# Moving the gate rows of a two-layer decoder trunk from the MLP stage to the output projection

## What was changed

Six things move. The rows of the MLP gate are loaded one step earlier (steps 8 and 9 in place of 9 and 10); pairs 12 and 13 are reduced among the residuals of the output projection, and pairs 14 and 15 take the places that 12 and 13 had in the MLP. TensorE's wait for `ada_done` in a head moves ahead of the first score. The second unit's low part at the layer boundary (step 24, slot 1) goes from VectorE to GpSimd. The next layer's rows are reduced on every second pair of the loop, two rows at a time, and the last four (pairs 22 and 23) behind the loop.

```diff
--- before.py
+++ after.py
@@ -312,22 +312,20 @@
                 for j in range(SLOTS):
                     load_weight(l, 7, j)
                     load_ada(b0 + (20 + j), j, 2 if j < 2 else SLOTS)
-                load_step(l, 8, 0, 0)
-                for i in range(2):
-                    load_step(l, 9 + i, 4, b0 + (24 + 4 * i))
+                load_step(l, 8, 4, b0 + 24)
+                load_step(l, 9, 4, b0 + 28)
+                load_step(l, 10, 0, 0)
                 with sp.Fori(0, 3) as i:
                     for q in range(4):
-                        def rows():
+                        load_step(l, i * 4 + (11 + q), 0, 0)
+                        if q % 2 == 0:
                             with sp.If(l < DEPTH - 1):
                                 for a in range(2):
-                                    load_ada(b0 + i * 6 + (32 + 2 * q + a), a, 2)
-                        load_step(l, i * 4 + (11 + q), 0, 0)
-                        if q < 2:
-                            rows()
-                        if q == 2:
-                            with sp.If(i < 2):
-                                rows()
+                                    load_ada(b0 + i * 4 + (32 + q + a), a, 2)
                 load_step(l, 23, 0, 0)
+                with sp.If(l < DEPTH - 1):
+                    for a in range(4):
+                        load_ada(b0 + (44 + a), a % 2, 2)
                 with sp.If(l < DEPTH - 1):
                     load_step(l, 24, 0, 0)
 
@@ -569,9 +567,8 @@
                     pe.wait_ge(cur_ready, l * HEADS + h + 1)
                     pe.wait_ge(qk_split, l * HEADS + h + 1)
                     pe.wait_ge(std_ready, l * HEADS + h + 1)
+                    pe.wait_ge(ada_done, l * ADAS + (SLOTS + EARLY))
                     for jt in range(TOKEN_TILES - 1):
-                        if jt == 2:
-                            pe.wait_ge(ada_done, l * ADAS + (SLOTS + EARLY))
                         out = ps[:, S_BANK[jt], S_COL[jt]:S_COL[jt] + T - jt * P]
                         keys, queries = slice(jt * P, (jt + 1) * P), slice(jt * P, T)
                         for i, (k, q) in enumerate(((k_hi, q_hi), (k_hi, q_lo), (k_lo, q_hi))):
@@ -1048,8 +1045,6 @@
                 norm_scale(n, 0)
                 split_lo(l, step, 0)
                 tiles(0, 0, 1)
-                if which == 0:
-                    split_lo(l, step, 1)
                 rest(1)
                 tiles(0, 2, 3, 4)
                 rest(2)
@@ -1279,11 +1274,16 @@
 
                 for j in range(SLOTS):
                     ada_pair(l, 10 + j // 2, FIRST_MODS + 20 + j // 2 * 2, j % 2)
+                def gate_ada(j):
+                    ada_pair(l, 12 + j // 2, M_GATE2 + j // 2 * 2, j % 2, later=True)
+
                 dve.wait_ge(mod_added, l * 24 + 12)
                 for j in range(SLOTS):
                     pe_has(l, U_OUT + j)
                     residual(j, j, M_GATE1)
                     split_lo(l, 7, j)
+                    if j:
+                        gate_ada(j - 1)
 
                 def out_rest(j):
                     pe_has(l, U_OUT + SLOTS + j)
@@ -1292,6 +1292,8 @@
                 for j in range(SLOTS):
                     dve.wait_ge(pe_half, l * 16 + j + 1)
                     residual(SLOTS + j, OUT_BANK[0][j], M_GATE1, HALVES[0])
+                    if j == 0:
+                        gate_ada(3)
                 dve.wait_ge(mod_added, l * 24 + 20)
                 norm_gain(l * 2 + 1, 1, mod[:, M_SC2:M_SC2 + KT], par[:, bass.ds(l * PARAMS + C_G2, KT)])
                 between(l, 8, l * XS + XS_H2, l * 2 + 1, 1, out_rest)
@@ -1384,22 +1386,19 @@
                 u_low(3, 0, 3)
                 t_second()
 
-                gate_pair(12, M_GATE2)
+                gate_pair(14, M_GATE2 + 4)
                 split_lo(l, 10, 0)
                 u_low(4, 0, 4)
                 t_low(T3, 1)
                 split_lo(l, 10, 1)
                 u_low(5, 0, 5)
                 t_low(T2, 2)
-                gate_pair(13, M_GATE2 + 2)
-                dve.wait_ge(mod_added, l * 24 + 22)
+                gate_pair(15, M_GATE2 + 6)
+                dve.wait_ge(mod_added, l * 24 + 24)
                 split_lo(l, 10, 2)
                 split_lo(l, 10, 3)
                 residuals(U_PLAIN, 0)
 
-                gate_pair(14, M_GATE2 + 4)
-                gate_pair(15, M_GATE2 + 6)
-                dve.wait_ge(mod_added, l * 24 + 24)
                 raw_loaded(11)
                 s3_sum()
                 s1_sum()
@@ -1422,14 +1421,9 @@
                             dve.wait_ge(pair_ps, l * (6 * PAIRS) + i * 24 + (6 * q + count))
                         residuals(i * 16 + (U_PAIR - 4 + 4 * q), 1 - q % 2)
                         split_lo(l, step, 3)
-                        def next_rows():
+                        if q % 2 == 0:
                             with dve.If(l < DEPTH - 1):
-                                gate_pair(i * 3 + (16 + q), i * 6 + 2 * q)
-                        if q < 2:
-                            next_rows()
-                        if q == 2:
-                            with dve.If(i < 2):
-                                next_rows()
+                                gate_pair(i * 2 + (16 + q // 2), i * 4 + q)
 
                         def next_early():
                             raw_loaded(step + 1)
@@ -1474,6 +1468,8 @@
                         split_lo(l, step + 1, 2)
 
                 with dve.If(l < DEPTH - 1):
+                    gate_pair(22, 12)
+                    gate_pair(23, 14)
                     dve.wait_ge(mod_added, l * 24 + 32)
                     norm_gain(l * 2 + 2, 0, mod[:, 1:2 * KT:2],
                               par[:, bass.ds(below(l * PARAMS + PARAMS + C_G1, DEPTH * PARAMS, KT), KT)])
@@ -1578,6 +1574,10 @@
                 clear_sum(l * 2 + 2)
                 added = l * SQ + SQ_MIX
                 for s in range(SQ_MLP):
+                    if s == 12:
+                        with pool.If(l < DEPTH - 1):
+                            pool.wait_ge(w_lo_done, l * UNITS + (24 * SLOTS + 2 * SLOTS + 1))
+                            split_lo(l, 24, 1)
                     add_square(l * 2 + 2, added, s, s % 2, HALVES[s // KT])
```

## The program it belongs to

```python
c_act = jax.nn.silu(c)
for l in range(DEPTH):
    mod = (c_act @ w_ada[l] + b_ada[l])[:, None, :]
    sh1, sc1, g1, sh2, sc2, g2 = jnp.split(mod, N_MOD, axis=-1)
    h = rms_norm(x, norm1_g[l]) * (1.0 + sc1) + sh1
    proj = h @ w_in[l]
    cb, cc, cu, q, k, v, gr = jnp.split(proj, IN_SPLITS, axis=-1)
    y_conv = cb * short_conv(cc * cu, conv_w[l])
    ...   # y_ret: retention of q, k, v in 4 heads, normalised, times silu(gr)
    mix = jnp.concatenate([y_conv, y_ret], axis=-1) @ w_out[l]
    x = x + g1 * mix
    h2 = rms_norm(x, norm2_g[l]) * (1.0 + sc2) + sh2
    x = x + g2 * (jnp.square(jax.nn.relu(h2 @ w_up[l])) @ w_down[l])
return rms_norm(x, final_g)
```

## Where the time went without the edit

| | before |
|---|---|
| median of 3 runs (lowest to highest) | 1176.28 us (1174.89 to 1176.74) |
| the profiled execution: its time, its span | 1174.89 us, 1173.1 us |
| granted TensorE clock, mean | 0.989 |
| busy: TensorE, its weight loads, VectorE | 1137.6 us (97%), 1000.3 us (85%), 845.3 us (72%) |
| busy: ScalarE, GpSimd | 558.2 us (48%), 182.1 us (16%) |
| `w_raw` load, 512 KB, issue to landing, median | 3.4 us |
| `ada_raw` load, 512 KB, issue to landing, median | 4.9 us |
| `reduce_ada` on VectorE, mean of one | 1241 ns |

### Its profile

How to read it: one execution, slowest core, us unless ns; L and a number is a source line. 1 busy time by engine, 2 the same in 40 slices (tenths; PEclk the granted TensorE clock), 3 DMA queues, 4 the chain that set the end, 5 groups by cost and what they waited for, 6 DMA issues and landing times.

```text
span 1173.1 us, 19843 instructions
## 1 busy us (share of the span) xinstructions
PE 1137.6 (97%) x6554; PEld 1000.3 (85%) x6554; DVE 845.3 (72%) x1255; ACT 558.2 (48%) x923; POOL 182.1 (16%) x140
## 2 busy tenths in 40 slices
PE   4999999999999999999999999999999999999996
PEld 2788888998798989989987888889978989989896
DVE  6877887577878687686578777776779576675754
ACT  6554444246445454454445545434544464554631
POOL 4385010320000000000215801104000000000003
PEclk7999999999999999999999999999999999999998
DMA  9773334342643343432255433424253233232312
GB/s 354 296 287 144 125 107 144 108 145 90 211 147 121 133 161 125 143 116 98 91 180 221 155 128 125 145 100 133 91 198 121 78 101 114 89 115 82 98 63 73
DMA packets 47076, 163.01 MB, mean 139 GB/s; under 512 B 5536, under 2 KB 7712, under 8 KB 46752
## 3 DMA queue, kind: packets, MB, share of 16 engines
q1 hardware_dynamic: 47008, 162.18, 39.9%
HBM read 160.06 MB, written 2.10 MB: 138 GB/s over the span
## 4 chain that ended last, share of the span: by engine, by line
PE 84%; DVE 5%; issue 4%; DMA 3%; ACT 3%; SPq 1%; POOL 0%; DVEq 0%; ACTq 0%; POOLq 0%
PE ps L347 19%; PE ps L349 19%; PE ps L348 19%; PE ps L500 7%; PE ps L502 7%; PE ps L501 7%; DMA w_raw<-weights 3%; PE ps L593 1%; PE ps L578 1%; PE ps L387 1%; DVE ada_raw L965 1%; PE ps L389 1%; PE ps L388 1%; DVE x L1099 1%; ACT w_hi L672 1%
## 5 line engine op out<-in xcount | busy, mean ns | idle before, releaser
L954 DVE TENSOR_TENSOR w_lo<-w_raw,w_hi 128x1024 fp32r<-128x1024 f32 (+1 forms) x194 | 232.4, 1200 | 203.0 <-ACT w_hi L672 201.9
L672 ACT CAST w_hi<-w_raw 128x1024 fp32r<-128x1024 f32 x196 | 196.0, 1002 | 107.2 <-PE ps L349 70.1
L347 PE MATMUL ps<-h_hi,w_hi 128*128 128x512 f32 (+1 forms) x576 | 213.7, 371 | 3.1 <-DVE w_lo L954 2.4
L347 PE MATMUL ps<-u_hi,w_hi 128*128 128x512 f32 (+1 forms) x576 | 211.7, 368 | 1.6 <-DVE x L1099 1.6
L348 PE MATMUL ps<-u_lo,w_hi 128*128 128x512 f32 (+1 forms) x576 | 210.8, 366 | 0.0
L349 PE MATMUL ps<-h_hi,w_lo 128*128 128x512 f32 (+1 forms) x576 | 210.7, 366 | 0.0
L348 PE MATMUL ps<-h_lo,w_hi 128*128 128x512 f32 (+1 forms) x576 | 210.6, 366 | 0.0
L349 PE MATMUL ps<-u_hi,w_lo 128*128 128x512 f32 (+1 forms) x576 | 210.5, 365 | 0.0
L1518 POOL TENSOR_TENSOR ssum<-ssum,buf_a 128x256 f32<-128x256 f32 (+1 forms) x56 | 50.4, 901 | 782.2 <-ACT buf_a L700 781.3
L1099 DVE SCALAR_TENSOR_TENSOR x<-ps,mod,x 128x512 f32<-128x512 f32 (+1 forms) x168 | 105.5, 668 | 43.7 <-PE ps L349 43.7
L347 PEld LDWEIGHTS ps<-h_hi,w_hi 128*128 128x128 f32 x576 | 108.6, 189 | 21.5 <-DVE w_lo L954 2.8
(11 more groups left out here) (172 smaller groups left out, 2173.3 us busy)
## 6 DMA issues: line engine op xcount, KB each, us to landing
w_raw<-weights SPq DMA_DIRECT2D x200, 512.0 KB, 3.4
ada_raw<-ada SPq DMA_DIRECT2D x80, 512.0 KB, 4.9
arena<-ada SPq DMA_DIRECT2D x16, 512.0 KB, 15.2
x<-xT SPq DMA_DIRECT2D x2, 1024.0 KB, 6.6
tab<-tables SPq DMA_DIRECT2D x2, 1024.0 KB, 14.1
outT<-x SPq DMA_DIRECT2D x8, 256.0 KB, 2.3
tab<-tables SPq DMA_DIRECT2D x1, 512.0 KB, 14.7
ident<-identity SPq DMA_DIRECT2D x1, 64.0 KB, 1.9
```

The source lines that it names most:

```text
L347: nc.tensor.matmul(out, wh, hi, start=first, stop=False, skip_group_check=True)
L672: nc.scalar.copy(w_hi[:, j, cols], w_raw[:, j, cols]).then_inc(w_hi_done, 1)
L954: nc.vector.tensor_tensor(w_lo[:, j, cols], w_raw[:, j, cols], w_hi[:, j, cols].bitcast(F32), ALU.subtract).then_inc(w_lo_done, 1)
```

## Forecast, written ahead of the run

The prediction took TensorE to bound the kernel and summed 1176.3 - 4.2 (MLP) + 7.6 (output projection) + 2.4 (early rows), with zero for the layer boundary, to 1182.1 us, range 1175.0 to 1187.0 us.

## On the chip

The edit cost 1.7% of the run time.

The changed kernel takes 1195.34 us (median of 4 runs, 1191.74 to 1198.23) against 1175.59 us before: the ratio is 1.0168, 95% interval 1.0137 to 1.0199. It is slower by 1.7%, outside the predicted range. The profiled execution took 1195.69 us, its span is 1193.8 us, 20.7 us more than before.

The account below looks back on a forecast made before the run.

Parts of the forecast that it names:

- What bounds the kernel: Whole kernel: TensorE bounds it, busy 1137.6 of 1173.1 us, so the change can only fill or add TensorE idle time.
- The gain in the MLP: Before the first pair's sums: TensorE's waits for s_lo (1.5 us per layer) and x go, about 4.2 us in both layers.
- The cost in the output projection: Late gate-row loads delay the third split by 0.5 us and mean of squares by 3.3 us: 7.6 us in all.
- The wait for the early rows ahead of the first score: Ahead of the first score: TensorE waits for the last early reduction, 1.2 us per layer, 2.4 us in all.
- The layer boundary: Between layers: GpSimd relieves VectorE by about 1.2 us, the last two pairs' late rows cost about as much: zero.
- The way to no loss: Output projection: rows land before VectorE reaches them, so it costs nothing and the time is 1174.5 us; no separate chance given.

## Review

### Why the prediction was wrong

The main cause of the slowdown is the move of the four gate rows of each layer into the output projection, where their loads go out too late and part of the reductions stand for GpSimd. With these rows put back alone the kernel took 1183.89 us in place of 1195.34 us; in the trace of the changed kernel the output projection is 9.6 and 8.6 us longer in the two layers, 18.2 us in all, and the MLP gives back some 5.5 us.

- **What bounds the kernel** was read rightly: TensorE is busy 97% of the span before, so a wait of TensorE is a longer kernel, and every stretch that grew has a wait of TensorE in it.
- **The gain in the MLP**, forecast as 4.2 us from the waits for `s_lo` and `x`, is there: 2.6 and 2.9 us, 5.5 us in all. It is seen alone where only the gate rows were moved, their loads were early and their factor was in PSUM, as nothing else differs from the kernel before there.
- **The cost in the output projection** is the step that failed. The mechanism was named (each row's load goes out only behind a weight that waits for a split, VectorE stands for it in order, and splits and residuals stand behind VectorE), but the term was 7.6 us and measured 18.2 us. Against the same matmuls of the kernel before, TensorE falls back in the first layer by 1.07, 1.48 and 5.19 us at three waits and by 1.8 us at a lower clock; the forecast had 0.5 us for the first, 3.3 us for the third and nothing for the others. Three things were left out or too small:
  - The loads took 4.6 us (221.61 to 226.16) and 5.2 us (234.33 to 239.56) to be of use, where 4.2 us had been put in from one load, though the median of such loads in the kernel before was 4.9 us; VectorE's waits for rows come to 3.00, 0.66 and 3.38 us in the first layer. With the four loads issued ahead of the weights the kernel took 1183.84 us: the late loads, with all that follows from them, are 11.5 us of the loss.
  - Reductions were priced at 1.2 us. Where an addition on GpSimd had begun before them they took up to 2.31 us. In the kernel with early loads one started at 227.24 us, 0.15 us behind the start of an addition that ended at 228.48 us; if it stood until then, 1.24 us of the 2.31 us are standing and 1.1 us its own work. In the changed kernel a reduction that began 0.48 us before such an end took 1.56 us, which leaves 1.1 us again. So the early loads still left 4.2 us per layer, in two waits of TensorE and the fall of the clock behind the longer one. With the factor read from PSUM, reductions beside such additions took 1.21 us, TensorE's waits in the stage were gone, and the kernel took 1170.08 us. The kernel before shows it already in this stage, between splits and additions: side by side they take 1.66 and 1.83 us, apart from each other 1.2 and 1.4 us.
  - A wait of TensorE can cost more than itself. After 4.94 us of idle time the granted clock was 0.50 until about 248.5 us, 1.2 GHz where 2.4 GHz is the full rate: 1.8 us more, and 1.5 us in the second layer.

  A smaller slip is in the readings: in the kernel before TensorE starts on the third split at 226.72 us and on the mean of squares at 235.36 us, where the forecast had 226.9 and 236.4 us. By an estimate from its own other terms, the right times would have added 0.5 us per layer.

  The Trainium skill, page "SBUF — State Buffer", section "Who interferes with whom", states that a VectorE instruction with two SBUF inputs contends with a GpSimd instruction that reads SBUF, that the order of issue decides which of the two blocks, and that a VectorE instruction with at most one SBUF input, outside the 2-port performance modes, does not contend with GpSimd. This case agrees: a reduction took 2.31 us where the addition had begun first; an addition of 128x256 took 1.03 us, in place of 0.72 to 0.78 us, where the reduction had begun first; and a reduction with one input in PSUM took 1.21 us.
- **The wait for the early rows ahead of the first score**, forecast as 1.2 us per layer, was right: TensorE waits 1.11 us in each layer, and the matmuls behind it start 1.3 us later.
- **The layer boundary** was forecast as zero and costs some 5.4 us (2.87 us longer with a gain of 2.6 us in the same stretch). That the last two rows arrive late was seen, but it was set off in full against the relief by GpSimd. With the next layer's rows put back alone this stretch is 4.65 us shorter: a wait of 2.87 us and, behind it, matmuls at the lower clock (one each 0.21 us, not 0.12 us, from 586.4 to 589.9 us), 1.5 us more. The split on GpSimd gave back little: it takes 2.55 us there against 1.2 us on VectorE, TensorE waits 1.24 us for it, and VectorE's `h_lo` beside it took 2.19 us in place of about 0.5 us; two waits of TensorE of 0.37 and 0.23 us that the kernel before has near this place are gone. No run takes this split back alone.
- **The way to no loss** that the prediction named, rows that land before VectorE reaches them and a time of 1174.5 us, was tried: with early loads and the rest of the change as it was, the kernel took 1183.84 us, and with only the gate rows moved and their loads early 1176.24 us, the same as before. Even then the reductions beside GpSimd cost about what the MLP gave back. It took the factor's copy in PSUM as well to come out 0.47% faster.

With the measured terms, -5.5 + 18.2 + 2.6 + 5.4 = 20.7 us, the sum meets the 20.7 us by which the span grew.

### What to carry to other kernels

When side work moves into an engine's queue, ask first when its data land: a load that stands behind another in the same queue goes out only when that one's wait is over, and its time to landing has to fit between there and the place where it is used. Then ask what runs on GpSimd at that place, since a two-input VectorE instruction from SBUF can take twice its time there (2.31 us against 1.21 us here); one input in PSUM freed it. An average over the span does not tell what fits at a place: VectorE was idle for 28% of the span before, but busy for 9.57 of the 10.32 us from 217.09 to 227.41 us where the rows were put, and yet the four reductions fitted in without a wait of TensorE once their rows were early and their factor was in PSUM.

### What the runs showed that was not expected

- The same reduction of 128x1024 float32 takes 1.21 us with its factor in PSUM and 2.31 us with both inputs in SBUF, each begun 0.15 us into an addition on GpSimd; that addition takes 1.37 to 1.39 us in both cases, so it is VectorE alone that pays when GpSimd was first. In the traces of the changed kernel and of those with early loads, every reduction from SBUF that began during such an addition ended 1.08 to 1.09 us after it, whether they overlapped for 0.48 or for 1.24 us.
- A drop of the granted clock to 0.50 followed waits of TensorE of 4.94, 4.08 and 2.87 us in the changed kernel. With waits of 1.74 to 1.75 us it came in both layers with early loads and the rest of the change, and in the first layer with only the gate rows moved, but stayed away in the second layer there (1.00). It stayed away too behind a wait of 2.53 us at the layer boundary in the run with early loads and the rest of the change. So the length of the wait alone does not set it; what does stays open.
